# Two more weight slots, and the second mixer's sums made by TensorE, in a two-layer hybrid trunk

## The chip, the cores and the metric

One Trainium2 chip, all 8 of its cores, each running the same program on its own chunk of 64 frames with no traffic between cores. The time is that of the slowest core, in device microseconds. TensorE (PE) multiplies, VectorE (DVE), ScalarE (ACT) and GpSimd (POOL) do the rest, SyncE (SP) issues the weight transfers.

## What is computed

Two layers. Each is half a SwiGLU feed-forward, a mixer, and half a SwiGLU feed-forward, each behind an RMS norm. The mixer is what the change touches:

```
proj = h @ w_in[i]                      # conv a|b, q, k, v, gate logits
u = a * sigmoid(b)
u = depthwise causal conv of u, 31 taps, + conv_b
u = silu(layer_norm(u, ln_g, ln_b))     # mean and variance over 1024 channels
y_a = u @ conv_w_out
q, k = rms_norm per head
y_b = window_sink_attention(q, k, v) @ attn_w_out
merged = sigmoid(g_A) * y_a + sigmoid(g_B) * y_b
h_res = h_res + merged @ w_out
```

x is 512 frames of 1024 channels, with 16 learned meta tokens in front; the feed-forward is 2816 wide. All in float32.

## The kernel before, in words

Channels lie on the 128 partitions, in `KD` = 8 tiles; tokens are the columns. A core works on its own chunk and what that needs of earlier ones, so the columns shrink: 208 in the first stage, 144 in the middle, 64 at the end. In the second mixer the conv input has 94 columns, the keys 144 and the rest 64.

The work is a list of 215 units (`UNITS`), in one fixed order that every engine follows. A unit is one weight transfer (1 MB, or 0.69 MB for half of a feed-forward's output) and the products on it. Each layer's mixer (`MIXER`) has `glu` 0 to 3, `k`, `glu` 4 and 5, `q` 0 to 3, `v`, `glu` 6 and 7, `gate` 0 to 7, then `att`, `conv` and `merge`, four of each. Behind it comes the second feed-forward, 22 units `in` and then `out` or, at the very end, 11 units `last`.

**Weight slots.** The transfers are issued by SP in the units' order, each into a slot that an earlier unit has left (semaphore `used`). `list_slots` makes the ring: 10 slots at first, and `MORE_AFTER` names units after which memory of earlier buffers becomes a further slot: three after the first feed-forward, four after the first mixer's conv, one and one in the third feed-forward's output. So a load waits for the unit 17 places ahead in the middle of the program and 19 in the second mixer.

**The conv.** Four of the eight tiles are convolved by VectorE (`taps`, L1412, one instruction a tap, the partial sum in PSUM), four by ScalarE and GpSimd together: ScalarE scales a shifted input (`scale_taps`, L807, into one of four `tapped` buffers), GpSimd adds it (`convolve`, L559). `TAPS_PER_STEP` and `SCALED_PER_STEP` say how many taps stand in each unit's step. When the conv is done, GpSimd adds the eight tiles into `acc` (`add_mean`, L546); one product with `ones` sums over partitions (`stat`, L1145); VectorE subtracts the mean (`centre`, L1464); ScalarE squares (`centred_squares`, L818); GpSimd adds; again `stat`; ScalarE takes the root (L709), VectorE inverts and scales, ScalarE applies Silu into `y` (L825), and `conv` 0 multiplies it.

**Rows.** In the second mixer q and gate units (`PAIRED`) and att, conv and merge units (`BY_TOKEN`) have the tokens as the stationary side. Their results are rows: ScalarE copies them out of PSUM into `ev` (L647 scaled, L642), TensorE transposes them (L980, L968) one unit later (`turn_unit`), and VectorE takes them (`take`; L1497 for q, L1500 for gate, L1507 for att and conv). The attention goes by four head groups here, one step each: `scores` on TensorE, `row_max` (L1442) on VectorE, `exps` (L728) on ScalarE, `normalise` (L1458) on VectorE, `turn` (L1226) on TensorE, `take_turned` on ScalarE, `mix_values` on TensorE. The activations that write `bait` (L943, L946) have no use but that ScalarE loads the table of a later function early.

Of the kernel before, what the change touches and what calls it, by code (L numbers as in the profile page):

```python
# [35 lines left out]
P = 128  # L36
# [81 lines left out]
def list_units():  # L118
# [19 lines left out]
    for l in range(DEPTH):  # L138
        feed_forward(2 * l)
        for kind, i in MIXER:  # L140
# [86 lines left out]
ADDS = KD - 1  # L227
SQUARED = [name for name in SUMS if name[0] != "mean"]
# [9 lines left out]
def build(nc, x, norm_gains, params, qk_gain, sinks, key_mask, token_mask, full, halves_w, out):  # L238
    ctx = ExitStack()
    with ctx:  # L240
# [31 lines left out]
        head_ones, head_cols = sb("head_ones", [P, P]), sb("head_cols", [P, 2])  # L272
# [15 lines left out]
        ao1, early = sb("ao1", [P, KD, CHUNK], at=last), ExitStack()  # L288
        ksq1 = sb("ksq1", [P, 2, WM], at=early)
        early.close()  # L290
        gates1 = sb("gates1", [P, 2, KD, CHUNK], at=last)
        more_wts = [sb(f"slot_h{n}", [P, BLOCKS, P], at=last) for n in range(4)]
        last.close()
        more_wts = more_wts[1:] + more_wts[:1]
        ao, gates = [ao0, ao1], [gates0, gates1]
# [4 lines left out]
        sb("below_ptb", [P, 2 * KF * NT + 4 * NT - 2 * P])  # L300
        ptb = sb("ptb", [P, 2, P])
# [5 lines left out]
        pw, pta = sb("pw", [P, 2, 2, PAD + KEYS]), sb("pta", [P, 2, P])  # L307
        v1, v2 = sb("v1", [P, NKV * HD]), sb("v2", [P, NKV * HD])

        def mixer_buffers(l, at):  # L310
            w, wc, wk, wm = width(GLU_COLS[l]), CONV_W[l], width(KEY_COLS[l]), width(MIX_COLS[l])
            wu = WU if l == 0 else w
            shapes = (("glu", [P, 2, 2, w]), ("gtanh", [P, 2, w]), ("ub", [P, U_SLOTS, wu]), ("cv", [P, KD, wc]),
                      ("kraw", [P, 2, wk]), ("ksq", [P, 2, wk]), ("kstd", [P, 2, wk]), ("kn", [P, 2, wk]),
                      ("kswap", [P, 2, wk]), ("tapped", [P, TAPPED, wc]), ("qb", [P, NKV, wm, 2]),
                      ("qsq", [P, NKV, wm, 2]))
            made = [ksq1 if name == "ksq" and l else sb(f"{name}{l}", shape, at=at) for name, shape in shapes]
            return MixerBuffers(*made, sb(f"y{l}", [P, KD, wm], at=at) if l == 0 else made[3])

        wide = ExitStack()  # L320
        mb = [mixer_buffers(0, wide)]
        wide.close()
# [3 lines left out]
        mb.append(mixer_buffers(1, ctx))  # L326
        ev = sb("ev", [P, 2, 2 * P])
        more_wts[3:3] = [sb(f"slot_m{n}", [P, BLOCKS, P]) for n in range(3)] + [slot_x]
        over_inner = ExitStack()
        more_wts.insert(7, sb("slot_g", [P, BLOCKS, P], at=over_inner))  # L330
        over_inner.close()
        gu, sg, kmask = sb("gu", [P, 2, 2, NT]), sb("sg", [P, 2, NT]), sb("kmask", [P, 2, KEYS])
# [1425 lines left out]
```

## Time and profile before

| | us |
|---|---|
| median of the runs | 793.21 (792.24 to 793.70) |
| the profiled execution | 793.16 |
| its span on the slowest core (6) | 791.6 |
| spans of the 8 cores | 786.7 to 791.6 |
| TensorE busy | 755.2 (95%) |
| VectorE, ScalarE, GpSimd busy | 311.0, 301.3, 179.3 |
| weight queue's share of 16 DMA engines | 80.8% |

Times in the rows are counted from the span's start on core 6. The second mixer runs from 609 to 723, the feed-forward behind it to the end. A row of the timeline merges like instructions that follow each other; a float32 product of TensorE is two of its passes, so x64 is 32 products. PEclk is the granted clock of TensorE as a share of 2.4 GHz.

### The profile page before, as it was taken

What the parts mean: (1) busy time and instruction counts of PE and PEld (TensorE: products, weight loads), DVE (VectorE), ACT (ScalarE), POOL (GpSimd) and SP (SyncE); (2) the same over time, 40 slices, a digit from 0 to 9 for tenths busy, and PEclk for the clock granted to TensorE, in tenths of its full rate; (3) what the DMA queues carried; (4) which work ended last, traced back from release to release, by engine and by line L of the source; (5) the groups of instructions that cost most, each with busy time, mean ns of one, the idle gap of its engine ahead of it and who ended that gap; (6) DMA issues with size and microseconds to landing.
All of it is one profiled execution on the core that took longest, in us unless ns stands there. A gap on an engine that the chain in (4) does not pass through costs nothing.

```text
span 791.6 us, 18224 instructions; the slowest of 8 cores (786.7 to 791.6 us)
## 1 busy us (share of the span) xinstructions
PE 755.2 (95%) x6307; PEld 691.7 (87%) x6307; DVE 311.0 (39%) x779; ACT 301.3 (38%) x765; POOL 179.3 (23%) x389
## 2 busy tenths in 40 slices
PE   4899999999999999999999999999999978899997
PEld 4899999999998889999999999999999846477652
DVE  3888887762494894211111111111111364722100
ACT  5555665432677885111000002000000567863110
POOL 2211111220575564011111001111001253611000
PEclk9899999999999999999999999999999999999999
DMA  8999545898784456799856999955699999999995
GB/s 233 331 336 335 179 147 182 258 317 253 263 273 161 161 166 223 256 305 335 296 188 192 267 337 343 337 188 184 200 319 338 337 343 325 305 332 339 335 340 192
DMA packets 33758, 212.73 MB, mean 269 GB/s; under 512 B 5250, under 2 KB 5508, under 8 KB 12420
## 3 DMA queue, kind: packets, MB, share of 16 engines
q1 hardware_dynamic: 33348, 211.20, 80.8%
q8 instruction: 52, 0.85, 0.5%
q10 hardware_dynamic: 320, 0.36, 0.1%
q14 instruction: 38, 0.31, 0.1%
HBM read 210.92 MB, written 0.26 MB: 267 GB/s over the span
## 4 chain that ended last, share of the span: by engine, by line
PE 82%; ACT 5%; issue 4%; DVE 4%; POOL 2%; DMA 1%; ACTq 0%; DVEq 0%; SPq 0%; POOLq 0%
PE po L961 33%; PE pscore L961 11%; PE po L1080 6%; PE ptr L961 5%; PE pscore L1080 5%; PE pscore L1023 5%; PE po L1082 3%; PE ptr L1048 2%; PE pscore L1082 2%; ACT tapped L807 2%; PE ptr L1080 2%; PE pscore L993 2%; POOL acc L546 1%; DMA resid<-in_x 1%; PE ptr L1082 1%
## 5 line engine op out<-in xcount | busy, mean ns | idle before, releaser
L559 POOL TENSOR_TENSOR cv<-cv,tapped 128x174 f32<-128x174 f32 (+1 forms) x240 | 98.5, 446 | 92.0 <-ACT tapped L807 91.2
L961 PE MATMUL po<-xg,wts 128*128 128x144 f32 (+2 forms) x608 | 84.7, 300 | 0.0
L1334 DVE TENSOR_TENSOR wlo<-wts,whi 128x2048 fp32r<-128x2048 f32 (+1 forms) x37 | 74.1, 2004 | 25.3 <-ACT whi L626 25.1
L961 PEld LDWEIGHTS po<-xg,wts 128*128 128x128 f32 x608 | 82.3, 190 | 0.8
L807 ACT ACTIVATE tapped<-ub,prm 128x174 f32<-128x174 f32 (+1 forms) x240 | 78.9, 387 | 4.8 <-POOL cv L559 2.2
L719 ACT ACTIVATE sg<-gu 128x144 f32<-128x144 f32 (+1 forms) x66 | 22.4, 342 | 142.7 <-DVE gu L1492 142.7
L626 ACT ACTIVATE whi<-wts 128x2048 fp32r<-128x2048 f32 (+1 forms) x37 | 62.5, 1688 | 24.0 <-PE po L1082 11.5
L1412 DVE SCALAR_TENSOR_TENSOR pstat<-ub,prm,pstat 128x174 f32<-128x174 f32 (+1 forms) x232 | 61.1, 339 | 0.5 <-DVE pstat L1412 0.4
L680 ACT ACTIVATE sq<-resid 128x144 f32<-128x144 f32 (+2 forms) x48 | 14.3, 323 | 123.4 <-DVE resid L1598 40.6
L1080 PE MATMUL po<-xw,whi 128*128 128x416 f32 x184 | 58.6, 380 | 2.8 <-DVE wlo L1343 2.8
L584 POOL TENSOR_TENSOR hp<-sg,gu 128x144 f32<-128x144 f32 x44 | 21.4, 489 | 150.8 <-ACT sg L719 150.8
L546 POOL TENSOR_TENSOR acc<-acc,sq 128x144 f32<-128x144 f32 (+3 forms) x48 | 31.1, 647 | 104.0 <-ACT sq L680 100.5
L1082 PE MATMUL po<-xw,wlo 128*128 128x208 f32 x184 | 48.6, 264 | 0.0
L961 PE MATMUL po<-xc,wts 128*128 128x144 f32 (+1 forms) x448 | 45.6, 274 | 0.0
L961 PEld LDWEIGHTS po<-xc,wts 128*128 128x128 f32 (+1 forms) x448 | 44.8, 175 | 0.3
L961 PE MATMUL pscore<-xc,wts 128*128 128x144 f32 x352 | 44.4, 286 | 0.0
L961 PEld LDWEIGHTS pscore<-xc,wts 128*128 128x128 f32 x352 | 43.7, 190 | 0.0
L1080 PEld LDWEIGHTS po<-xw,whi 128*128 128x128 f32 x184 | 35.8, 195 | 3.6 <-issue 3.2
L584 POOL TENSOR_TENSOR hf<-sg,gu 128x208 f32<-128x208 f32 x22 | 15.7, 712 | 93.5 <-ACT sg L719 93.5
L1082 PEld LDWEIGHTS po<-xw,wlo 128*128 128x128 f32 x184 | 36.4, 198 | 0.0
L1492 DVE TENSOR_TENSOR gu<-po,rms 128x288 f32<-128x288 f32 x20 | 9.2, 458 | 69.2 <-PE po L961 69.2
L1080 PE MATMUL pscore<-xw,whi 128*128 128x416 f32 x112 | 34.5, 370 | 0.0
(291 smaller groups left out, 1457.3 us busy)
## 6 DMA issues: line engine op xcount, KB each, us to landing
wts<-in_full SPq DMA_DIRECT2D x110, 1024.0 KB, 12.7
slot_h<-in_full SPq DMA_DIRECT2D x28, 1024.0 KB, 13.4
wts<-in_halves_w SPq DMA_DIRECT2D x35, 704.0 KB, 4.2
slot_m<-in_full SPq DMA_DIRECT2D x18, 1024.0 KB, 12.0
slot_x<-in_full SPq DMA_DIRECT2D x6, 1024.0 KB, 15.9
slot_m<-in_halves_w SPq DMA_DIRECT2D x6, 704.0 KB, 5.5
slot_g<-in_full SPq DMA_DIRECT2D x4, 1024.0 KB, 16.1
slot_h<-in_halves_w SPq DMA_DIRECT2D x5, 704.0 KB, 4.2
```

Source lines behind the costliest of these rows:

```text
L546: tt(acc[:, 0:w], first if m == 1 else acc[:, 0:w], tile, ALU.add).then_inc(acc_done, 1)
L559: tt(mb[l].cv[:, j, 0:w], mb[l].cv[:, j, 0:w], mb[l].tapped[:, n % TAPPED, 0:w], ALU.add).then_inc(tap_added, 1)
L584: tt(dst, sg[:, n % 2, 0:w], gu[:, n % 2, 1, 0:w], ALU.mult).then_inc(h_done, 1)
L626: func(whi[:, s % SPLIT_SLOTS, 0:w.blocks, :], weights(u)[:, 0:w.blocks, :], ACT.Copy).then_inc(hi_done, 1)
L719: func(sg[:, n % 2, 0:w], gu[:, n % 2, 0, 0:w], ACT.Silu).then_inc(silu_done, 1)
L807: func(mb[l].tapped[:, n % TAPPED, 0:w], src, ACT.Identity, scale=scale).then_inc(tap_scaled, 1)
L961: ins = mm(dst[f, :], weights(u)[:, b, f], operand(k), start=begin and n == 0, stop=last and n == len(blocks) - 1, skip_group_check=True)
L1023: ins = mm(pscore[r, p % 2, 0:2 * P], normed(norm_of(w), k, cols(MINE)), wt, start=k == 0, stop=k == KD - 1, skip_group_check=True)
L1080: mm(dst[:, 0:2 * c], whi[:, s, b, :], operand[:, k, 0:2 * c], start=begin, stop=False, skip_group_check=True)
L1082: ins = mm(dst[:, 0:c], wlo[:, s, b, :], operand[:, k, 0:c], start=False, stop=last, skip_group_check=True)
L1334: tt(wlo[:, s, 0:n, :], weights(u)[:, 0:n, :], whi[:, s, 0:n, :].bitcast(F32), ALU.subtract)\
L1412: tap_step[j] = step(stt(partial, src, scale, partial, ALU.mult, ALU.add))
```

## The change

What it does, part by part:

- **Slots.** `MORE_AFTER` gets a fifth slot after the first mixer's conv and loses the one at the end of the third feed-forward's output. The first two `glu` units of the second layer (`ONCE`) get slots of their own, used once and loaded without waiting for one. There are 21 slots instead of 19. For this the second mixer's buffers (`first1`, `ao1`, `gates1`) move in memory, `head_ones` is filled in the first mixer and no longer at the start, and the clearing of `pw`'s edges comes one unit later in the second layer.
- **Taps.** The tables of taps per step become one per layer; the first layer's is unchanged, the second's has fewer taps in the early steps of VectorE, and fewer per step on ScalarE.
- **Gate rows.** ScalarE's scaled copy of gate rows to `ev` goes to VectorE (semaphore `gate_rows`); the q rows stay.
- **Sums.** In the second layer mean and variance are each summed by eight products of `ones` with the tiles themselves (`sums_of_tiles`) instead of seven additions on GpSimd and one product. All eight squares have room at once (`squared`). The mean's products stand behind `att` 0 and not ahead of it, the variance's behind `att` 2 and not `att` 1. The `Sqrt` bait stands behind the last gate's tanh.
- **First mixer.** GpSimd's additions of tiles 2 and 3 to the mean stand among its last taps and not behind them.

```diff
-CONV_AFTER, MEAN_AFTER, VAR_AFTER = ("gate", KD - 1), ("gate", KD - 1), ("att", 1)
+CONV_AFTER, MEAN_AFTER, VAR_AFTER = ("gate", KD - 1), ("gate", KD - 1), (1, 2)
-TAPS_PER_STEP = {"glu": 10, "k": 10, "q": 8, "v": 10, "gate": 10}
-SCALED_PER_STEP = {"glu": 8, "k": 8, "q": 6, "v": 10, "gate": 7}
+TAPS_PER_STEP = ({"glu": 10, "k": 10, "q": 8, "v": 10, "gate": 10}, {"glu": 5, "k": 5, "q": 8, "v": 8, "gate": 9})
+SCALED_PER_STEP = ({"glu": 8, "k": 8, "q": 6, "v": 10, "gate": 7}, {"glu": 7, "k": 8, "q": 6, "v": 8, "gate": 6})
...
-MORE_AFTER = ((UNIT_OF["out", 0, KD - 1, 1],) * 3 + (UNIT_OF["conv", 0, KD // 2 - 1, 0],) * 4
-              + (UNIT_OF["out", LAST - 1, 0, 1], UNIT_OF["out", LAST - 1, KD - 1, 1]))
+MORE_AFTER = ((UNIT_OF["out", 0, KD - 1, 1],) * 3 + (UNIT_OF["conv", 0, KD // 2 - 1, 0],) * 5
+              + (UNIT_OF["out", LAST - 1, 0, 1],))
+ONCE = tuple(UNIT_OF["glu", DEPTH - 1, i, 0] for i in range(2))
...
+        if u in ONCE:
+            s = SLOTS + len(MORE_AFTER) + ONCE.index(u)
+        else:
+            s = SLOTS + MORE_FROM.index(u) if u in MORE_FROM else ring.pop(0)
+            ring.append(s)
...
+SUMMED_BY_PE = (("mean", DEPTH - 1), ("var", DEPTH - 1))
...
+                    if (j, k) == (POOL_TILES[3], CONV_K // 2) and ("mean", l) not in SUMMED_BY_PE:
+                        add_mean(l, 2, 4)
...
+            def sums_of_tiles(name, w):
+
+                l = name[1]
+                if name[0] == "mean":
+                    pe.wait_ge(conv_done, len(DVE_TILES) * (l + 1))
+                for n, j in enumerate(MEAN_ORDER if name[0] == "mean" else range(KD)):
+                    if name[0] == "mean":
+                        if j in POOL_TILES:
+                            pe.wait_ge(tap_added, len(ADDED) * l + ADDED.index((j, CONV_K - 1)) + 1)
+                        src = mb[l].cv[:, j, 0:w]
+                    else:
+                        pe.wait_ge(sq_done, KD * SQ_OF[name] + j + 1)
+                        src = squared(l, j)
+                    ins = mm(pstat[:, 0:w], ones[:, :], src, start=n == 0, stop=n == KD - 1)
+                ins.then_inc(stat_ready, 1)
...
-                if (kind, i) == MEAN_AFTER and at:
+                if (kind, i, at) == ("att", 0, 1):
                     stat(("mean", at), CONV_W[at])
-                if (kind, i) == VAR_AFTER and at:
+                if (kind, i, at) == ("att", 2, 1):
                     stat(("var", at), CONV_W[at])
...
+                    if kind == "gate" and u in TOKEN_OF:
+                        n = TOKEN_OF[u]
+                        dve.wait_ge(used, u + 1)
+                        dve.wait_ge(rows_turned, n - 1)
+                        ts(ev[:, n % 2, :], row_sums(u), trms[:, 2:3], None, ALU.mult).then_inc(gate_rows, 1)
```

What stands in a row on TensorE from the last gate unit (`xc` times a slot) to the first conv unit (`cv`) of the second mixer, before (`ao` is an att unit, `ident,ev` a transpose of rows):

```order
L1007 MATMUL po<-slot_m,xc 64x256 x8
L1145 MATMUL pstat<-acc,ones 128x64
L993 MATMUL pscore<-slot_g,ao 64x128 x16
L980 MATMUL po<-ident,ev 128x128 x2
L993 MATMUL pscore<-slot_m,ao 64x128 x16
L1145 MATMUL pstat<-acc,ones 128x64
L968 MATMUL po<-ident,ev 128x128
L993 MATMUL pscore<-slot_x,ao 64x128 x16
L968 MATMUL po<-ident,ev 128x128
L993 MATMUL pscore<-wts,ao 64x128 x16
L968 MATMUL po<-ident,ev 128x128
L993 MATMUL pscore<-wts,cv 64x128 x16
```

And in the changed kernel:

```order
L1039 MATMUL po<-slot_h,xc 64x256 x8
L1025 MATMUL pscore<-wts,ao 64x128 x16
L1177 MATMUL pstat<-cv,ones 128x64 x8
L1012 MATMUL po<-ident,ev 128x128 x2
L1025 MATMUL pscore<-wts,ao 64x128 x16
L997 MATMUL po<-ident,ev 128x128
L1025 MATMUL pscore<-wts,ao 64x128 x16
L1177 MATMUL pstat<-sq,ones 128x64 x8
L997 MATMUL po<-ident,ev 128x128
L1025 MATMUL pscore<-slot_g,ao 64x128 x16
L997 MATMUL po<-ident,ev 128x128
L1025 MATMUL pscore<-wts,cv 64x128 x16
```

The single products on `acc` have become eights on `cv` and `sq`, each one att unit later.

ScalarE from the taps of gate 2 to the Silu of the conv (`cv` out of `cv`), before:

```order
L807 ACTIVATE tapped<-ub,prm 128x64 x7
L647 ACTIVATE ev<-po,trms 128x256
L807 ACTIVATE tapped<-ub,prm 128x64 x7
L789 ACTIVATE gates<-gates,prm 128x64 x4
L647 ACTIVATE ev<-po,trms 128x256
L818 ACTIVATE sq<-cv 128x64 x8
L943 ACTIVATE bait<-eps 128x1
L642 ACTIVATE ev<-pscore 128x128
L789 ACTIVATE gates<-gates,prm 128x64 x4
L642 ACTIVATE ev<-pscore 128x128
L709 ACTIVATE std<-pstat,eps 128x64
L946 ACTIVATE bait<-eps 128x1
```

And in the changed kernel:

```order
L833 ACTIVATE tapped<-ub,prm 128x64 x12
L815 ACTIVATE gates<-gates,prm 128x64 x4
L833 ACTIVATE tapped<-ub,prm 128x64 x13
L844 ACTIVATE sq<-cv 128x64 x8
L668 ACTIVATE ev<-pscore 128x128
L815 ACTIVATE gates<-gates,prm 128x64 x4
L958 ACTIVATE bait<-eps 128x1
L668 ACTIVATE ev<-pscore 128x128 x2
L735 ACTIVATE std<-pstat,eps 128x64
L975 ACTIVATE bait<-eps 128x1
L851 ACTIVATE cv<-cv,prm 128x64 x8
```

Here 13 taps stand behind the tanh of gates 4 and 5 where the squares stood, the copies to `ev` of gate rows are gone, and the `Sqrt` bait is the last function ahead of `std` but for copies.

VectorE from the read of `v` to the second head group's score maximum (`smax`), before:

```order
L1625 TENSOR_SCALAR v<-po,trms 64x256
L1626 TENSOR_SCALAR v<-po,trms 80x256
L1384 TENSOR_TENSOR glu<-po,rms 128x188
L1442 TENSOR_REDUCE smax<-pscore 128x2
L1444 TENSOR_TENSOR negm<-smax,nqr 128x2
```

And in the changed kernel:

```order
L1680 TENSOR_SCALAR v<-po,trms 64x256
L1681 TENSOR_SCALAR v<-po,trms 80x256
L1464 SCALAR_TENSOR_TENSOR pstat<-ub,prm,pstat 128x64 x8
L1436 TENSOR_TENSOR glu<-po,rms 128x188
L1494 TENSOR_REDUCE smax<-pscore 128x2
```

Eight taps have come in between.

## Rows read from the trace of the kernel before

**Rows 1.** Waits of TensorE: who waited for whom, us in total, times, longest
```profile
PE po L980 <- ACT ev L647: 6.1, 3, 5.0
PE pstat L1145 <- POOL acc L546: 5.7, 2, 2.9
```

**Rows 2.** Timeline of SP and TensorE: start, us, instruction, count, idle before
```profile
674.96 7.27 SPq L516 DMA_DIRECT2D wts<-in_full  x3
683.63 0.33 SPq L516 DMA_DIRECT2D slot_h<-in_full  x1
...
750.65 1.66 SPq L516 DMA_DIRECT2D wts<-in_full  x1
...
778.70 7.04 PE L1048 MATMUL ptr<-wts,hs 128*64 128x512 f32 x32
```

**Rows 3.** DMA issues of 674:676, then of 750:752; last number us to landing
```profile
wts<-in_full SPq DMA_DIRECT2D x1, 1024.0 KB, 6.6
...
wts<-in_full SPq DMA_DIRECT2D x1, 1024.0 KB, 32.1
```

**Rows 4.** Stretches: us, busy PE, PEld, DVE, ACT, POOL, PEclk, DMA share, GB/s
```profile
640.10:643.50 3.40, 0.12 (x1) 0.15 (x2) 3.00 (x15) 3.40 (x13) 3.40 (x13) 1.00 1.01 362
643.50:646.90 3.40, 3.40 (x16) 1.77 (x17) 2.86 (x14) 3.09 (x13) 3.09 (x12) 0.50 1.02 358
691.30:694.70 3.40, 0.87 (x12) 0.83 (x14) 0.35 (x3) 0.40 (x1) 1.58 (x5) 1.00 0.99 316
694.70:698.10 3.40, 3.40 (x32) 2.74 (x28) 0.79 (x7) 2.88 (x9) 1.91 (x7) 0.50 1.01 337
```

**Rows 5.** Timeline of TensorE, a q unit and a gate unit
```profile
643.87 3.44 PE L1007 MATMUL po<-wts,xc 128*64 128x256 f32 x16
...
666.17 1.95 PE L1007 MATMUL po<-slot_h,xc 128*64 128x256 f32 x16
```

**Rows 6.** Timeline of ScalarE, the taps ahead of the first `ev`
```profile
639.04 3.83 ACT L807 ACTIVATE tapped<-ub,prm 128x64 f32<-128x64 f32 x14
```

**Rows 7.** Timeline of VectorE, from the key norm's taps to the second `smax`
```profile
635.19 2.04 DVE L1412 SCALAR_TENSOR_TENSOR pstat<-ub,prm,pstat 128x64 f32<-128x64 f32 x10
...
660.06 0.48 DVE L1626 TENSOR_SCALAR v<-po,trms 80x256 f32<-80x256 f32 x1
660.47 0.34 DVE L1384 TENSOR_TENSOR glu<-po,rms 128x188 f32<-128x188 f32 x1
661.10 0.46 DVE L1442 TENSOR_REDUCE smax<-pscore 128x2 f32<-128x288 f32 x1 [0.30 <-PE pscore L1205]
```

**Rows 8.** Timeline of ScalarE, last gate steps
```profile
686.36 1.85 ACT L807 ACTIVATE tapped<-ub,prm 128x64 f32<-128x64 f32 x7
...
690.24 1.05 ACT L789 ACTIVATE gates<-gates,prm 128x64 f32<-128x64 f32 x4
```

**Rows 9.** Timeline of GpSimd, last taps and the mean
```profile
686.90 4.10 POOL L559 TENSOR_TENSOR cv<-cv,tapped 128x64 f32<-128x64 f32 x14 [0.72 <-ACT tapped L807]
690.96 2.62 POOL L546 TENSOR_TENSOR acc<-acc,cv 128x64 f32<-128x64 f32 x6
```

**Rows 10.** Timeline of TensorE: head sums, mean, att 0, variance, conv 0, a merge
```profile
651.20 1.05 PE L1175 MATMUL pov<-head_cols,qsq 128*128 128x2 f32 x8
...
693.83 0.41 PE L1145 MATMUL pstat<-acc,ones 128*128 128x64 f32 x2 [2.83 <-POOL acc L546]
694.17 3.21 PE L993 MATMUL pscore<-slot_g,ao 128*64 128x128 f32 x32
...
699.90 0.43 PE L1145 MATMUL pstat<-acc,ones 128*128 128x64 f32 x2
...
705.17 2.50 PE L993 MATMUL pscore<-wts,cv 128*64 128x128 f32 x32 [0.17 <-ACT cv L825]
...
720.88 2.08 PE L961 MATMUL po<-gates,slot_h 128*64 128x64 f32 x64
```

**Rows 11.** Timeline of ScalarE, the root of the variance
```profile
701.16 1.28 ACT L709 ACT_TABLE_LOAD   x1
702.45 0.31 ACT L709 ACTIVATE std<-pstat,eps 128x64 f32<-128x64 f32 x1
```

More of the change, by code:

```diff
@@ L227 @@
 ADDS = KD - 1
+SUMMED_BY_PE = (("mean", DEPTH - 1), ("var", DEPTH - 1))
+ADDS_BEFORE = [ADDS * sum(name not in SUMMED_BY_PE for name in SUMS[:q]) for q in range(len(SUMS) + 1)]
 SQUARED = [name for name in SUMS if name[0] != "mean"]
@@ L287, in build, with first_buffers, query_buffers @@
         last.close()
[L288 to L292, printed above, removed]
+        def first_buffers(l, at):
+            w, wc, wk = width(GLU_COLS[l]), CONV_W[l], width(KEY_COLS[l])
+            wu = WU if l == 0 else w
+            shapes = (("glu", [P, 2, 2, w]), ("gtanh", [P, 2, w]), ("ub", [P, U_SLOTS, wu]), ("cv", [P, KD, wc]),
+                      ("kraw", [P, 2, wk]), ("kstd", [P, 2, wk]), ("kn", [P, 2, wk]), ("kswap", [P, 2, wk]),
+                      ("tapped", [P, TAPPED, wc]))
+            return {name: sb(f"{name}{l}", shape, at=at) for name, shape in shapes}
+        def query_buffers(l, at):
+            return {name: sb(f"{name}{l}", [P, NKV, width(MIX_COLS[l]), 2], at=at) for name in ("qb", "qsq")}
+        first1 = first_buffers(1, last)
         last.close()
-        more_wts = more_wts[1:] + more_wts[:1]
-        ao, gates = [ao0, ao1], [gates0, gates1]
+        sb("below_slots", [P, 3 * KD * WM], at=last)
+        more_wts = [sb(f"slot_h{n}", [P, BLOCKS, P], at=last) for n in range(3)]
+        last.close()
         with_low = ExitStack()
@@ L306, in build @@
         split.close()
[L307 to L322, printed above, removed]
+        once = ExitStack()
+        once_wts = [sb(f"slot_e{n}", [P, BLOCKS, P], at=once) for n in range(len(ONCE))]
+        once.close()
         rows_late = ExitStack()
@@ L459, in all_keys, with by_scalar @@
             return key_cols(l, *KEY_COLS[l])
+        def by_scalar(u):
+            return sum(UNITS[v].kind != "gate" for v in BY_TOKEN if v < u)
         def row_sums(u):
@@ L559, in convolve @@
                     tt(mb[l].cv[:, j, 0:w], mb[l].cv[:, j, 0:w], mb[l].tapped[:, n % TAPPED, 0:w], ALU.add).then_inc(tap_added, 1)
-                    if (j, k) == (POOL_TILES[1], CONV_K - 1):
+                    if (j, k) == (POOL_TILES[1], CONV_K - 1) and ("mean", l) not in SUMMED_BY_PE:
                         add_mean(l, 0, 2)
+                    if (j, k) == (POOL_TILES[3], CONV_K // 2) and ("mean", l) not in SUMMED_BY_PE:
+                        add_mean(l, 2, 4)
             def add_mean(l, first, end):
@@ L604, in _ @@
                         add_square(("norm", n), m, width(NORM_COLS[n]))
-                if (kind, i) == ("glu", 0):
+                if (kind, i) == ("glu", at):
                     pool.wait_ge(used, u + 1)
@@ L609, in _ @@
                     convolve(at)
-                if (kind, i) == CONV_AFTER:
-                    add_mean(at, 2, KD)
+                if (kind, i) == CONV_AFTER and ("mean", at) not in SUMMED_BY_PE:
+                    add_mean(at, 4, KD)
                     for m in range(KD):
@@ L942, in _ @@
                     centred_squares(at)
-                    func(bait[:, 2 * at:2 * at + 1], eps1[:, :], ACT.Sqrt)
-                if (kind, i) == VAR_AFTER:
+                    if (kind, at) not in PAIRED:
+                        func(bait[:, 2 * at:2 * at + 1], eps1[:, :], ACT.Sqrt)
+                if (kind, i) == ("att", VAR_AFTER[at % 2]):
                     root(("var", at), CONV_W[at])
@@ L986, in token_unit @@
                 pe.wait_ge(w_in[SLOT_OF[u]], 16 * USE_OF[u])
-                if n >= 2:
-                    pe.wait_ge(rows_out, n - 1)
+                if n >= 2 and UNITS[BY_TOKEN[n - 2]].kind != "gate":
+                    pe.wait_ge(rows_out, by_scalar(BY_TOKEN[n - 2]) + 1)
                 for k in range(KD):
@@ L1609, in _ @@
                         if at == 0:
+                            for h in range(2):
+                                for a in range(2):
+                                    nc.vector.memset(head_ones[HALVES[h], a * HD:(a + 1) * HD], float(a == h))\
+                                        .then_inc(heads_done, 1)
                             step(nc.vector.memset(mb[at].ub[:, :, U_META - TAIL:U_META], 0.0))
@@ L1643, in _ @@
                 if kind in TAP_STEPS:
-                    taps(at, inputs, TAPS_PER_STEP[kind] // 2)
+                    taps(at, inputs, TAPS_PER_STEP[at][kind] // 2)
                 if score is not None and kind != "v":
@@ L1652, in _ @@
                     centre(at)
-                if (kind, i) == VAR_AFTER:
+                if (kind, i) == ("att", VAR_AFTER[at % 2]):
                     scale_rows(at)
```

70 lines of the change are left out of this document (46 added, 24 removed).

## The prediction

> **What bounds the kernel now.** Start with the list of TensorE's waits. A wait for a weight transfer is not in it; the long ones of the second mixer are for ScalarE's `ev` (the row sums of a q or gate pair copied out of PSUM) and for GpSimd's last addition to `acc` [rows 1]. Then the weights. The last slot is filled by a transfer issued at 750.65 that lands 32.1 us later, at 782.8 [rows 2, 3]. The last four units run 7.04 us from 778.70, so the fourth starts at about 778.70 + 3 x 1.76 = 784.0 [rows 2]. The slack is 1.2 us. So more slots shorten nothing by themselves, while a mixer that got over 1.2 us faster would run into the transfers without them. The mark for all that follows is the first product of the conv projection, at 705.17 [rows 10]: behind it nothing is changed, so each microsecond it comes earlier is one off the end, while the weights keep up.
>
> The clock of TensorE is the third thing to see. Behind the waits that stand ahead of 643.87 and 693.83 the granted clock was 0.50 for 3.4 us (1.2 instead of 2.4 GHz) [rows 4]. One q unit then took 3.44 us instead of 1.95 [rows 5], the first att unit 3.21 [rows 10].
>
> **The change part by part.**
>
> *Slots.* In the second mixer's stretch the load of a unit waits for the unit 21 places ahead of it instead of 19, from `glu` 5 to `gate` 6, and again 19 from `gate` 7 on. Nothing waited for a load, so this is 0. As cover: two `glu` weights no longer wait for a slot. All landings move up some 6 us, until the queue runs dry around 675, where its loads again wait for gate units. The first load of `in`, issued at 674.96, landed 6.6 later, at 681.6 [rows 2, 3], and the 32 behind it took (782.8 - 681.6) / 32 = 3.16 each. The load of `in` 3, issued at 683.63 [rows 2], is then the last that finds the queue nearly empty: 5.5 us to land (my estimate, one less than with the load ahead of it that the first had), then 29 x 3.16, so the last lands at 780.8. Slack becomes about 3 us. That is enough for every case below. The moved `head_ones` memsets stand on VectorE in the first mixer, where TensorE runs without a gap, and in that mixer two GpSimd additions come earlier, ahead of a stat product that TensorE's own order times: 0.
>
> *First wait, for `ev`.* VectorE does 5 taps instead of 10 after the key norm; 10 take 2.04 [rows 7], so ScalarE gets the `glu` it waits for 1.0 earlier, and has 13 taps instead of 14 ahead of `ev` (14 take 3.83 [rows 6]): -1.3 in all, a wait of 3.7 instead of 5.0.
>
> *What takes it back.* The taps left out come later: 8 now stand on VectorE between `v` and the score maximum of the second head group. VectorE goes from `v` at 660.06 straight to `smax` at 661.10 [rows 7]. 8 x 0.20 = 1.6 more, less the 0.3 it now waits there: +1.3. The chain maximum, exponential, normalise, transpose is serial from there, so the attention ends where it did. Net 0.
>
> *Gate stage.* Four `ev` go from ScalarE to VectorE (0.45 each, as the read of `v` from PSUM: 0.48 [rows 7]). TensorE's two shorter waits for `ev`, 6.1 - 5.0 = 1.1 together [rows 1], go: the gate products end 1.1 earlier, at 689.9. But the path is not there; it is the taps of ScalarE and GpSimd. In this stage stood 42, and 49 stand now, since earlier steps have fewer. Of the last, 13 follow the last tanh of four (690.24, 1.05 us [rows 8]), which can start some 0.8 earlier, at 689.4. GpSimd lags ScalarE's first tap by 0.54 (686.36 against 686.90) and did 14 additions in 4.10 [rows 8, 9]: 689.4 + 1.0 + 0.5 + 13 x 0.293 = 694.7 for the last addition, against 691.0.
>
> *Mean by products.* GpSimd's six additions took 2.62 [rows 9]; they go, and eight products come. What does a product cost when eight follow each other? It is two passes, with 64 columns moved over 128 columns of weights. Lower bound: the merge products, 64 passes of 64-column weights in halves that run side by side, 2.08 us, so 0.065 per pair [rows 10]. Upper bound: the eight passes of L1175 over 1.05, 0.131 each. I take that row less the single stat product: (1.05 - 0.41) / 6 = 0.107 [rows 10], as its weights are 128 columns wide too; so 1.7 for eight, 0.64 for the three that stand behind the last GpSimd tile. The mean is then there at 694.7 + 0.1 + 0.64 + 0.15 = 695.6, against 694.24: +1.4.
>
> TensorE: Matmul & The Clock Gate of the Trainium skill (section on LDWEIGHTS) has a weight load take its columns / 1.2 ns whatever the contraction; an estimate by it is 16 x 107 = 1.7 us for eight. It speaks against the change: the `ones` are loaded again for each of the sixteen passes.
>
> *From mean to conv.* Before, TensorE went mean, att 0 (3.21), att 1, variance at 699.90 [rows 10], and ScalarE then loaded a table at 701.16 before `std` at 702.45 [rows 11]. Now att 0 stands ahead of the mean, and the variance behind att 2. From 695.6: transposes 0.35; att 1 2.0; a wait of 0.45, as `ev` of att 0 stands behind eight squares (2.0) on ScalarE; transpose 0.3; att 2 2.0; eight products 1.8: variance at 702.5. Then either TensorE (transpose 0.3, att 3 2.0, transpose 0.3: 705.1) or ScalarE (`std` at once, since its table is there; Silu table 1.28, first `y`: 704.9). The conv starts at about 705.1. **Sum: 705.1 - 705.17, so 0 within 0.1**, with -0.9 if a product costs the lower bound, +0.3 at the upper.
>
> A table load is 1.28 us in the rows, with the next function 0.01 behind it [rows 11]. The change saves two of four, 2.6 us of ScalarE, but not on the path, as the variance comes from TensorE's order. ScalarE: Activation LUTs of the Trainium skill (What ACT_TABLE_LOAD costs) adds a drain of 1.38 us; the trace shows none, and by the page the saving would be 5.3 us, equally off the path.
>
> The span was 791.6 and that execution 793.16; the median is 793.21, so a change of the span is one of the median: 793.2 - 0.1, and 0.1 more as the middle of the two bounds lies below 0. Forecast **793.0 us**.
>
> **The rivals.**
>
> *A, faster: the clock.* The first wait is 1.3 shorter; if the clock no longer falls there, q takes 1.95 instead of 3.44, and these 1.5 stay, as the chain behind is serial. With products at the lower bound it is -2.4, so 790.8; in the middle 791.3. For it: in the 3.4 us before the fall TensorE was busy only 0.12 [rows 4], and would be 1.4 now. Against it: three quarters of that wait is left.
>
> *B, slower: the clock at the mean.* TensorE still idles over 2 us from att 0 to the last tap. Before, the fall (0.87 busy in the 3.4 us ahead, then 0.50 [rows 4]) hit att 0, while ScalarE had the path, and cost next to nothing. Now TensorE's order has the path: att 1 takes 3.21 instead of 1.97, the transposes and products near it 0.3 more, +1.5: 794.7. It decides as soon as the clock falls between mean and variance. A second fall, in the attention that now waits 1.3 longer at one transpose, would bring 795.5.
>
> *C: the slots miss.* If loads landed as before, every gain over 1.2 would be lost: A gives 792.0 at best. Against it: no wait stands on a load, and the queue's own waits are for slots. Chance 0.03, within A's.
>
> **How the numbers follow.** About 0.2% (1.6 us) is what a measurement tells from no change. The forecast has 0.42 (all of it same); A 0.30, of which 0.25 lies under 791.6; B 0.18, of which half lies over 794.8; 0.10 for taps that end up to 3 us earlier than I worked out (0.07 under 791.6), or later (0.03 over 794.8). That gives faster 0.32, same 0.56, slower 0.12. The range takes in A at its best and B with its second fall: 790.4 to 795.3.
>
> **What would show it.** `ev` of the first q pair starts 1.3 earlier; eight taps stand between `v` and `smax`, and the second `pw` comes when it did; the last tap of GpSimd is 3 to 4 us later than 691.0 and the mean later than 694.24; eight products take 1.0 to 2.1; the conv starts within 1 us of where it did; the last weight lands some 3 us before its use. Most likely to be wrong: the end of the taps, which rests on three queues feeding each other, and whether the clock falls.

## The result

The changed kernel took 795.54 us (median of 7 runs, 794.64 to 796.09), the kernel before 793.39 beside it on the same chip (7 runs): ratio 1.0026, 95% interval 1.0017 to 1.0036. That is 2.1 us slower, 2.5 more than the 793.0 of the prediction, and outside its range (790.4 to 795.3) by 0.2. It is the side of rival B: 0.8 above its price of 794.7, and what it gives with a second fall of the clock, 795.5. The range was said to take in that case, but it ends 0.2 below it.

The profiled execution took 795.55, with a span of 794.0 on core 3. Spans and clocks of two of the eight cores:

```profile
core: us from the first to the last instruction, mean granted TensorE clock
...
core 2: 793.4 us, clock 0.984
core 3: 794.0 us, clock 0.982
...
```

The span of the slowest core is one draw of eight, and kernels here differ by 1 to 3 us. So four marks are read on each of the eight cores, as starts of instructions in TensorE's and ScalarE's timelines, and averaged: the first product of the second mixer (the first with 94 columns, at 606.8 before and 607.0 after), the first `ev`, the last transpose of `pw`, the first conv product. The columns of the table are the stretches from one mark to the next and from the last to the end of the span, in us, for all kernels of this study; the kernels e1 to e14 come below. (The expectations count the first stretch from an earlier place, some 46 us ahead of the mixer's first product: their 79.0 is the 32.8 of the table.)

| kernel | mixer start to first `ev` | to last `pw` transpose | to first conv product | to the end | ratio to before, 95% |
|---|---|---|---|---|---|
| before | 32.8 | 34.0 | 28.5 | 87.4 | 1 |
| after | 31.6 | 35.8 | 30.1 | 87.7 | 1.0026 (1.0017 to 1.0036) |
| e1 slots alone | 32.9 | 33.9 | 27.5 | 86.8 | 0.9988 (0.9977 to 0.9999) |
| e2 no TensorE sums | 31.9 | 35.2 | 32.0 | 87.8 | 1.0073 (1.0053 to 1.0093) |
| e3 slots and sums | 32.7 | 33.8 | 27.4 | 88.0 | 0.9998 (0.9987 to 1.0009) |
| e4 old tap tables | 32.5 | 34.0 | 25.9 | 88.1 | 0.9995 (0.998 to 1.001) |
| e6 no taps in step `v` | 31.8 | 33.5 | 27.9 | 87.8 | 0.999 (0.9978 to 1.0002) |
| e7 ScalarE's old table | 31.7 | 35.0 | 26.6 | 89.7 | 1.0007 (0.9993 to 1.002) |
| e8 mean behind att 1 | 31.9 | 35.2 | 30.3 | 87.7 | 1.0032 (1.0018 to 1.0047) |
| e10 e6 and e7 | 32.6 | 33.6 | 26.1 | 89.4 | 0.9981 (0.9969 to 0.9993) |
| e10 again (e14) | 31.7 | 34.2 | 26.1 | 90.0 | 0.9982 (0.997 to 0.9993) |
| e11 e10, old slots | 31.7 | 34.2 | 26.1 | 89.8 | 0.9988 (0.9975 to 1.0001) |
| e12 e10, shifted stream | 31.4 | 34.3 | 26.7 | 89.1 | 1.0009 (0.9982 to 1.0035) |
| e13 TensorE kept busy | 31.6 | 35.3 | 28.1 | 88.4 | 1.0023 (0.9996 to 1.0049) |

(e6, e7, e8 and e9 first ran on a chip on which the kernel before itself took 871 us; e6 to e8 were run again and stand here by that, two cores of the profile of e7 that were slowed in the same way are left out of its row, and of e9 only the place of a gap is used.) Stretches repeat within some 0.9 between two profiles of one kernel (e10, e14), so it is groups of kernels that tell.

The waits of TensorE after, against [rows 1]:

```profile
engine line waited for: us in total, times, longest us
...
PE ptr L1278 <- DVE pw L1510: 4.9, 5, 1.5
PE po L1012 <- ACT ev L673: 3.7, 1, 3.7
...
PE po L990 <- issue: 2.1, 2, 1.1
PE pstat L1177 <- POOL cv L583: 1.8, 1, 1.8
```

The first wait for `ev` is 3.7, and the two small ones are gone. The wait for GpSimd ahead of the mean is 1.8 instead of 2.83 [rows 10]. The waits for `pw` are 4.9 instead of 4.6, and those that the profile puts down to nothing 2.1 instead of 1.6. Taken together TensorE waits less than before, and yet the kernel is slower. The timeline of TensorE shows where, from att 0 to conv 0:

```profile
start us, us, engine line op out<-in xcount [idle before <-releaser]
...
688.50 1.92 PE L1025 MATMUL pscore<-wts,ao 128*64 128x128 f32 x32
690.35 1.10 PE L1177 MATMUL pstat<-cv,ones 128*128 128x64 f32 x8
693.22 1.94 PE L1177 MATMUL pstat<-cv,ones 128*128 128x64 f32 x8 [1.77 <-POOL cv L583]
694.96 0.63 PE L1012 MATMUL po<-ident,ev 128*128 128x128 f32 x2
695.52 3.68 PE L1025 MATMUL pscore<-wts,ao 128*64 128x128 f32 x32
699.13 0.48 PE L997 MATMUL po<-ident,ev 128*128 128x128 f32 x1
699.54 2.18 PE L1025 MATMUL pscore<-wts,ao 128*64 128x128 f32 x32
701.65 2.00 PE L1177 MATMUL pstat<-sq,ones 128*128 128x64 f32 x16
...
706.11 2.09 PE L1025 MATMUL pscore<-wts,cv 128*64 128x128 f32 x24 [0.19 <-ACT cv L851]
```

The same eight passes take 1.10 ahead of the wait and 1.94 behind it, and att 1 takes 3.68 where att 0 took 1.92. From att 1 to conv 0 there is no wait of TensorE over 0.2: its order is the path. The granted clock in this stretch (columns as in [rows 4]):

```profile
689.80:693.20 3.40, 1.65 (x20) 1.35 (x17) 0.28 (x1) 2.89 (x11) 3.40 (x13) 1.00 0.96 308
693.20:696.60 3.40, 3.38 (x20) 3.07 (x22) 1.32 (x9) 0.84 (x5) 0.15 (x1) 0.50 1.06 340
696.60:700.00 3.40, 3.40 (x31) 2.85 (x29) 0.37 (x2) 3.31 (x11) 0.00 (x0) 0.50 0.99 352
```

It is 0.50, that is 1.2 GHz, from 693.2 to 700. On all eight cores the clock falls at this place; before, it did on five of eight (cores 1 and 3 to 6). After, it stays at 0.50 for 6.8 us on cores 1 to 5 and for 3.4 us on cores 0, 6 and 7; from att 0 to conv 0 the first take 17.5 to 17.7, the others 16.1. Before, the fall hit att 0 while ScalarE had the path: from att 0 to conv 0 it was 10.8 to 11.0 on the cores with the fall and 10.8 to 10.9 on those without.

Ahead of it the steps went much as forecast. VectorE has the eight taps between `v` and the second maximum:

```profile
657.69 0.48 DVE L1681 TENSOR_SCALAR v<-po,trms 80x256 f32<-80x256 f32 x1
658.09 1.65 DVE L1464 SCALAR_TENSOR_TENSOR pstat<-ub,prm,pstat 128x64 f32<-128x64 f32 x8
659.65 0.35 DVE L1436 TENSOR_TENSOR glu<-po,rms 128x188 f32<-128x188 f32 x1
659.91 0.45 DVE L1494 TENSOR_REDUCE smax<-pscore 128x2 f32<-128x288 f32 x1
```

The last taps of GpSimd end at 693.35, 17.8 behind the start of the last `pw` transpose, where it was 14.4 before (core 6):

```profile
689.72 3.63 POOL L583 TENSOR_TENSOR cv<-cv,tapped 128x64 f32<-128x64 f32 x13 [1.12 <-ACT tapped L833]
```

And behind conv 0 stands something that the prediction had not looked for. Ahead of the very last pass of the last merge unit, TensorE waits for nothing that the profile shows:

```profile
722.07 2.08 PE L990 MATMUL po<-gates,wts 128*64 128x64 f32 x63
725.17 0.27 PE L990 MATMUL po<-gates,wts 128*64 128x64 f32 x1 [1.02 <-issue]
```

It does so on all eight cores, at the same pass, for 0.37 to 1.51 us.

### The profile page after: what moved, and what is told of

Read it like the earlier page. It is cut to its first block, busy times and chain, and to the rows that moved or that the text cites. A ratio compares the mean times of both kernels' runs of the same rounds, so it can differ in the third digit from the quotient of the medians.

```text
span 794.0 us, 18249 instructions; the slowest of 8 cores (788.2 to 794.0 us)
## 1 busy us (share of the span) xinstructions
PE 762.6 (96%) x6335; PEld 697.2 (88%) x6335; DVE 311.3 (39%) x783; ACT 298.1 (38%) x759; POOL 175.8 (22%) x375
## 4 chain that ended last, share of the span: by engine, by line
PE 84%; ACT 5%; issue 4%; DVE 4%; POOL 1%; DMA 1%; ACTq 0%; SPq 0%; DVEq 0%; POOLq 0%
PE po L990 33%; PE pscore L990 11%; PE po L1112 6%; PE ptr L990 5%; PE pscore L1112 5%; PE pscore L1055 5%; PE po L1114 3%; PE ptr L1080 2%; PE pscore L1025 2%; PE pscore L1114 2%; ACT tapped L833 2%; PE ptr L1112 2%; PE po L1160 1%; DMA resid<-in_x 1%; PE ptr L1114 1%
## 5 line engine op out<-in xcount | busy, mean ns | idle before, releaser
L990 PE MATMUL po<-xc,wts 128*128 128x144 f32 (+1 forms) x576 | 56.4, 273 | 0.0
L990 PEld LDWEIGHTS po<-xc,wts 128*128 128x128 f32 (+1 forms) x576 | 55.4, 172 | 0.4
L570 POOL TENSOR_TENSOR acc<-acc,sq 128x144 f32<-128x144 f32 (+3 forms) x42 | 29.1, 694 | 104.8 <-ACT sq L706 102.1
L990 PE MATMUL po<-hp,wts 128*128 128x144 f32 x352 | 43.8, 286 | 0.0
L990 PEld LDWEIGHTS po<-hp,wts 128*128 128x128 f32 x352 | 43.4, 190 | 0.0
L610 POOL TENSOR_TENSOR hf<-sg,gu 128x208 f32<-128x208 f32 x22 | 16.9, 769 | 89.4 <-ACT sg L745 89.4
L990 PE MATMUL pscore<-xc,wts 128*128 128x144 f32 x288 | 36.3, 286 | 0.0
## 6 DMA issues: line engine op xcount, KB each, us to landing
slot_m<-in_full SPq DMA_DIRECT2D x22, 1024.0 KB, 12.9
slot_x<-in_full SPq DMA_DIRECT2D x5, 1024.0 KB, 12.9
```

What stands on the lines that cost most here:

```text
L570: tt(acc[:, 0:w], first if m == 1 else acc[:, 0:w], tile, ALU.add).then_inc(acc_done, 1)
L610: tt(dst, sg[:, n % 2, 0:w], gu[:, n % 2, 1, 0:w], ALU.mult).then_inc(h_done, 1)
L990: ins = mm(dst[f, :], weights(u)[:, b, f], operand(k), start=begin and n == 0, stop=last and n == len(blocks) - 1, skip_group_check=True)
```

## Experiments

**Theories.** T: the new tap tables lose the time, since they leave more taps for the end and make the mean late. P: the products and the new order lose it, by the clock (rival B). I: the gap in the last merge unit belongs to a place in TensorE's instruction stream. First the change is taken apart.

**e1, the slots alone.** The kernel after with the old tables, `ev` of the gates on ScalarE, GpSimd's sums and the old order. The memory layout and two early additions to `acc` stay as after:

```
-SUMMED_BY_PE = (("mean", DEPTH - 1), ("var", DEPTH - 1))
+SUMMED_BY_PE = ()
-..., {"glu": 5, "k": 5, "q": 8, "v": 8, "gate": 9})
+..., {"glu": 10, "k": 10, "q": 8, "v": 10, "gate": 10})
```

> The kernel before with the two more weight slots and their memory layout alone (old tap tables, gate ev on ScalarE, sums by GpSimd, old order). If slots and loads cost nothing, as predicted: 793.4, and the marks averaged over the cores stay: first q ev 79.0 us after the mixer's first product, first conv product 62.6 after that, within 0.3. Rival (loads moved together, or the layout, disturb TensorE): at least 1 us of the 2.1 lost is seen here, 794.4 or more.

Measured: 0.9988, 791.99 us in the median: if anything faster, and not slower. The marks say what it is: the stretch with the mean is 1.0 shorter. Two of GpSimd's six last additions now stand ahead of the last taps, and the wait on core 0 is 1.9 instead of 2.8:

```profile
PE pstat L1189 <- POOL acc L569: 1.9, 1, 1.9
```

In the changed kernel they are gone from the second mixer, so this gain belongs to e1 alone, and the prediction's 0 for the additions of the first mixer is not touched by it. Slots and layout cost nothing.

**e2, no TensorE sums.** `SUMMED_BY_PE = ()` and the old order; tap tables and gate `ev` as after.

> The kernel after with GpSimd's additions and the old order in place of the TensorE sums; taps and gate ev stay as after. Theory T (the tap tables lose the time: 49 taps are left for the gate stage instead of 42, so GpSimd's last tap comes 4.2 later): last tap at 692.0 as after, 6 additions 2.6, mean at 694.9, att 0 behind it, first conv product 11 to 12 later, near 706, so 797 (slower than after). Theory P (the products and the new order lose it, by the clock that falls in the wait for the mean): the first conv product back near 702.5 and 793.5.

Measured: 1.0073 (798.49, three runs), conv at 705.0 on average. TensorE waits 6.8 for the last addition:

```profile
695.17 0.66 PE L1193 MATMUL pstat<-acc,ones 128*128 128x64 f32 x2 [6.79 <-POOL acc L570]
695.76 3.68 PE L1022 MATMUL pscore<-wts,ao 128*64 128x128 f32 x32
```

Theory P as written falls: without the products it is slower still. The tables, with the gates' `ev` on VectorE, cost 4.5 us here (e2 against e1, 32.0 against 27.5 in the third stretch), and the products and the order give back 1.9 of that.

**e3, slots and sums; e4, after with the old tables.** e3 undoes tables and gate `ev`, e4 the tables alone.

> Slots and TensorE sums with the new order; old tap tables, gate ev on ScalarE. Theory T: last tap near 687.8 as before, under att 0, so the mean is there 2 us earlier than before, no clock fall there, first conv product near 700.5, 791.8 plus up to 0.8 if TensorE still stalls ahead of the last merge product (theory I: this stall belongs to a place in its instruction stream, and 28 more products are ahead of it). Theory P: 795 as after less the attention's 0.9, 794.5.

> The kernel after with the tap tables of before alone. Theory T: wait for the first ev back at 5.0, attention 34.0 instead of 35.8 from the first ev to the last pw turn, last tap at 688 or earlier, first conv product 701 to 702, 792.5. Theory P: att 1 at the half clock still, first conv product 704, 795.

Measured: e3 0.9998 (792.78), e4 0.9995 (792.03). In both, the last tap ends under att 0, and no core's clock falls between 686 and 700; e4 on core 0:

```profile
688.58 1.92 PE L1025 MATMUL pscore<-wts,ao 128*64 128x128 f32 x32
690.42 2.00 PE L1177 MATMUL pstat<-cv,ones 128*128 128x64 f32 x16
692.26 0.39 PE L1012 MATMUL po<-ident,ev 128*128 128x128 f32 x2
692.58 1.97 PE L1025 MATMUL pscore<-wts,ao 128*64 128x128 f32 x32
```

The conv comes 3.3 earlier than before in e4 (698.9 against 702.2). So theory T holds: the tables lose the time. What they save at the first `ev` is 0.9 (e4 against after, e1 against e2). Between e3 and e4 only the gates' `ev` differs: on VectorE it makes the third stretch 1.5 shorter, which the prediction had off the path. Both kernels give part of their gain back behind conv 0, of which more below.

**e6, no tap of VectorE in step `v`; e7, ScalarE's and GpSimd's table as before.** Each undoes one number or one row of the tables:

```
-{"glu": 5, "k": 5, "q": 8, "v": 8, "gate": 9}
+{"glu": 5, "k": 5, "q": 8, "v": 0, "gate": 9}
```

```
-{"glu": 7, "k": 8, "q": 6, "v": 8, "gate": 6}
+{"glu": 8, "k": 8, "q": 6, "v": 10, "gate": 7}
```

> The kernel after with VectorE's taps of the step v set from 8 to 0; all else as after. The prediction's step (these 8 taps stand ahead of the maximum of the second head group and lengthen the chain by 1.3): the wait for the first q ev stays 3.7, from that ev to the last pw turn it is 34.0 to 34.6 instead of 35.8, the gate stage starts 1.3 earlier, its length is set by ScalarE's and GpSimd's taps and stays, 794.2. Rival (the attention is longer by the half clock that now falls at the first ev, or by ScalarE's taps): 35.5 or more stays, 795.5.

> The kernel after with the tap table of ScalarE and GpSimd (7, 8, 6, 8, 6 a step) put back to 8, 8, 6, 10, 7; VectorE's table as after. If the 13 taps behind the last tanh make the mean late: GpSimd's last tap lies under att 0, TensorE does not wait for the mean, its clock does not fall there; from the last pw turn to the first conv product 26 to 27 instead of 30.1; the first ev 0.3 later. 792. Rival (the mean is late by VectorE's taps): 795.5 stays.

Measured: e6 0.999, e7 1.0007. e6 shortens the attention by 2.3, as the first theory says (1.3 had been forecast), and, unexpected, the third stretch by 2.2. Its waits ahead of the mean are 1.49 together, little less than 1.77, but lie in two pieces, and the clock does not fall on seven of eight cores. Core 2:

```profile
683.95 1.92 PE L1025 MATMUL pscore<-wts,ao 128*64 128x128 f32 x32
686.49 1.08 PE L1177 MATMUL pstat<-cv,ones 128*128 128x64 f32 x8 [0.62 <-POOL cv L583]
688.43 1.13 PE L1177 MATMUL pstat<-cv,ones 128*128 128x64 f32 x8 [0.87 <-POOL cv L583]
689.40 0.39 PE L1012 MATMUL po<-ident,ev 128*128 128x128 f32 x2
689.72 1.97 PE L1025 MATMUL pscore<-wts,ao 128*64 128x128 f32 x32
```

On the eighth (core 4) it falls at 690, for 3.4 us, and there att 0 to conv 0 takes 15.9 instead of 14.6 to 14.7: 1.2 for this fall. Why the waits split in e6 was not tried. e7 brings the conv as far forward as told (26.6 in the third stretch), but took 793.43 and not 792, since the last stretch is 1.9 longer than in e6 (89.7 against 87.8), as in e10 below.

**e8, the mean behind att 1.** One line of TensorE's order:

```
-                if (kind, i, at) == ("att", 0, 1):
+                if (kind, i, at) == ("att", 1, 1):
                     stat(("mean", at), CONV_W[at])
```

> The kernel after with the eight products of the mean behind att 1 instead of att 0 in TensorE's order: the work is the same, and att 1 fills the wait for GpSimd's last tap. Clock theory (the wait of 1.8 lets the clock fall, and att 1 and the products behind it run at half of it, on the path): no wait and no fall, att 1 takes 2.0 instead of 3.7, eight products 1.1 instead of 1.9, first conv product 1.7 to 2.5 earlier, 793.5. Rival (the path is ScalarE's, from the mean over the squares to the variance, or TensorE then waits for the squares and the clock falls there): the first conv product is not earlier than after by over 0.5, 795.5 or more.

Measured: 1.0032. The rival is right. (Its second half, the wait for the squares, was added after a first run of this kernel; before that run, the expectation was 793.5 with a rival that had only ScalarE's path in it, 795.) The wait for GpSimd goes, and another takes its place, behind ScalarE's squares; the clock falls there, on all cores. Core 1:

```profile
693.13 2.00 PE L1177 MATMUL pstat<-cv,ones 128*128 128x64 f32 x16
697.56 0.45 PE L997 MATMUL po<-ident,ev 128*128 128x128 f32 x1 [2.43 <-ACT ev L668]
697.93 3.18 PE L1025 MATMUL pscore<-wts,ao 128*64 128x128 f32 x32
```

**e13, TensorE kept busy in the wait.** This separates the late last tap from the clock. Six products that nobody reads are put where TensorE waits:

```
+                        if n == 4:
+                            for _ in range(6):
+                                mm(pov[:, 0:w], ones[:, :], mb[l].cv[:, MEAN_ORDER[0], 0:w], start=True, stop=True)
```

> The kernel after with six more products on ones (128 x 64, into a free PSUM tile that nobody reads) between the fourth and the fifth product of the mean, where TensorE waits 1.77 for GpSimd: 12 passes of 0.137 are 1.6 us. Clock theory: no fall there, att 1 takes 2.0 instead of 3.7, the other eight passes of the mean 1.1 instead of 1.9, the first conv product 2.0 to 2.5 earlier than after, 793.3. Rival (the wait is what costs, the clock's fall is hidden behind ScalarE's squares and ev): the first conv product as in after within 0.5, 795.5.

Measured: on seven of eight cores no fall, and there att 0 to conv 0 is 14.9, where after has 17.05 on average. On the eighth, with a fall of 3.4 us, it is 16.1. Core 0, the timeline and the stretch behind the mean's first half:

```profile
688.16 1.10 PE L1180 MATMUL pstat<-cv,ones 128*128 128x64 f32 x8
689.10 1.50 PE L1173 MATMUL pov<-cv,ones 128*128 128x64 f32 x12
691.04 1.13 PE L1180 MATMUL pstat<-cv,ones 128*128 128x64 f32 x8 [0.43 <-POOL cv L583]
692.00 0.39 PE L1012 MATMUL po<-ident,ev 128*128 128x128 f32 x2
692.32 1.97 PE L1025 MATMUL pscore<-wts,ao 128*64 128x128 f32 x32
```

```profile
692.50:695.90 3.40, 3.05 (x52) 2.72 (x52) 1.53 (x10) 3.08 (x14) 0.00 (x0) 1.00 1.03 328
```

Twelve useless passes take 2.0 us out of the mean stage, while the last tap stands where it did in after (17.6 behind the last `pw` transpose in both). This is rival B's mechanism, shown by itself. It is not the whole of the loss. e4, which has the same order of TensorE and the last tap early, takes 12.9 from att 0 to conv 0. Of the 4.2 by which after is longer, the fall is 2.2 and the late last tap 2.0. In the profiles the end is 2.3 earlier than after's on average (789.95 against 792.22). The runs show less: a median of 794.58 beside 793.73 for before, so 0.9 slower and not 2.1, with an interval that takes in both after and before (one of the twelve runs took 804.79). That the fall costs some 2 us at the conv is shown; how much of it reaches the end in every execution is not.

**e10, e6 and e7 together; e14, again; e11, with the old slots.** e10 also has 10 for VectorE's taps in a gate step. e11 puts back nine more slots instead of eleven, each from the unit it had before.

> The changes of e6 and e7 together on the kernel after (no tap of VectorE in step v, 10 instead of 9 in the gate steps; ScalarE's and GpSimd's table as before): the early first ev without the two prices. If both steps are as told and add up: first ev 78.5 after the mixer's first product, 34.0 from there to the last pw turn, 26 from there to the first conv product, so this lies at 699.0 where after has 704.5 and before 702.2 (averages over the cores); 791.0, faster than both. Rival (the weights end it: TensorE then waits for the last transfers of the last stage): 792 or more, with a wait on a slot in the last 15 us.

> e10 with the slots of before: nine more slots instead of eleven, each from the same unit on as before. The prediction puts the slots at 0 as long as nobody waits for a weight, and the slack of the last weight at 1.2 before. e10's conv starts 3.4 us before that of before (698.8 against 702.2, averages), so 2.2 of it would be lost to the transfers: from the start of the last stage to the end 71 instead of 69.8, 793.0. Rival (the loads are not bound by the slots then, but by the transfers' own rate): 791.4 as e10, within 0.3.

> e10 again, beside e11 and e12 on the same chip: 0.998 of before, 791.4, with a short wait on the last weights on most cores.

Measured: e10 0.9981 and 0.9982 (791.40 and 792.38), faster than both kernels, though by hardly more than can be told from no change; e11 0.9988. The marks add up as told: the conv starts 2.7 to 3.4 before that of before. But the last stretch takes 1.9 to 2.6 back. TensorE now waits for weights; e14:

```profile
PE ptr L1080 <- DMA slot_m<-in_full: 1.8, 2, 1.3
```

The last weight lands at 780.2 on average before, at 780.6 after, 779.1 in e1, 779.8 and 781.1 in e10 and e14, and at 781.0 in e11: whatever the slots, and however early the mixer is done. With the two more slots the 40th load from the last lands 7 us earlier (649.6 after, 656.9 before). But that lead is gone at the 32nd from the last, which lands at 682.8 after and 682.9 before: it is issued at about 676 in both, when a slot comes free, and the queue has little to do until then (its busy share on core 6 is 0.77 and 0.55 in the two stretches of 10 us from 660 on, where it was 0.98 in both before). From there on the landings lie 3.1 to 3.2 apart in before, after, e11 and e14. So behind 683 the queue's own rate is the limit, and the second half of e11's expectation is right: the slots carry 0.3 at most (the mean of the spans over cores and runs is 788.7 with the old slots in e11, 788.4 with the new in e14).

**e12 and e9, the stream of TensorE shifted.** e12 is e10 with 8 products at the program's start instead of 9, e9 is e4 with 5 instead of 9.

> e10 with 8 products at the program's start instead of 9, so the stream of TensorE is two records shorter ahead of the mixer. Theory I (a place in the stream): the gap ahead of the last merge product is gone on all cores, and stands on the first records of in 0, where TensorE waits some 0.4 for x; from the first conv product to the start of in 0 it is 18.3 instead of 19.5, and to the end 0.4 less in all. Rival: the gap stays ahead of the last merge product, 19.5.

> The kernel with the old tap tables, slots, TensorE sums and gate ev on VectorE (e4), and 5 products at the program's start (its warm-up) instead of 9. Theory I: the gap of 0.4 to 1.5 ahead of the last merge product belongs to a place in TensorE's instruction stream, at the 5874th matmul record; with 8 records fewer ahead it falls on the 8th record of in 0 of the last stage, and is not seen ahead of the last merge product on any core; conv 0 to in 3 takes 18.5 instead of 19.3. Rival (the gap belongs to the work: a buffer, a transfer, a port): it stays ahead of the last merge product. The time: 0.8 less than e4 by theory I if the first products are not slower, 0.5 or so more than that if they start at the lower clock.

Measured: counted from the program's start, the gap stands at pass 5874 in all kernels with the sums and an unshifted stream (5873 in e3), on six to eight cores each. In after that is the last merge pass; in e13, which has twelve more passes ahead, it is still 5874, twelve merge passes earlier. In e12, whose stream has two passes less there, the merge unit is whole, and the gap stands right behind it at pass 5873, on seven cores; core 1:

```profile
714.20 2.08 PE L990 MATMUL po<-gates,wts 128*64 128x64 f32 x64
717.91 0.33 PE L997 MATMUL po<-ident,ev 128*128 128x128 f32 x1 [1.62 <-issue]
```

In e9 it stands in `in` 0, at pass 5872, on all eight cores, for 0.3 to 1.2. The profile puts it down to VectorE's `xc`, but that was written at 729.56, 0.28 before the gap ends, and before runs through the same place without a wait on the cores that have no gap there:

```profile
728.56 0.65 PE L1055 MATMUL pscore<-wts,xc 128*64 128x256 f32 x4
729.84 2.38 PE L1055 MATMUL pscore<-wts,xc 128*64 128x256 f32 x20 [0.63 <-DVE xc L1414]
```

And in before, whose stream is 28 passes shorter there, four cores have a gap of 0.3 to 0.6 at pass 5875, inside `in` 0. A second such place is pass 4672 or 4673, in the first `glu` units, in every kernel. Others, of 0.2 to 1.3 and in some of the kernels and cores only, stand at 4798 and 4923, and at 5635 and 5754, so that neighbouring places lie 119 to 126 passes apart. So theory I holds as to the place. The shift did not hide the gap: e12 takes 19.5 from conv 0 to `in` 0, like e10, and not the 18.3 expected. What fills the gap is not settled; the page of the profile has two queues named instruction, and at this place the weight queue is full, but no run takes one of these away.

## Why the prediction was wrong, step by step

*Slots.* Right as to time (0, e1 and e11). Wrong in the working: the last landing was to come 2 us earlier, and it came 0.4 later on average. The rate of the last 29 loads was as told (3.14 against 3.16). The step that missed is the load of `in` 3, which was to find the queue nearly empty and land in 5.5: it took 8.2, as three loads that had waited for slots stood just ahead of it. The slack was 3.9 in after on average, because the mixer was later, where before had 1.7.

*First wait.* Right on core 3: 3.7. Over the eight cores it went from 4.8 to 3.9. From the mixer's start to the first `ev`, the five kernels with both new tables but for step `v` (after, e2, e6, e8, e13) average 31.75, and before, e1, e3 and e4 32.7: -0.95, against -1.3.

*What takes it back.* Right: eight taps stand where told, and the attention takes 35.4 in after, e2, e8 and e13, 33.9 in before, e1, e3 and e4: +1.4, against +1.3. The net of the two is some +0.5 where 0 was forecast.

*Gate stage.* Right: the last tap of GpSimd stands 3.5 later behind the last `pw` transpose (starts, 8 cores: 17.6 against 14.1), where 3.7 was forecast with that transpose unmoved.

*Mean by products.* The size was too low. Sixteen passes behind each other took 2.00, so 0.125 each and not 0.107, near the upper bound of 0.131: 0.4 for the 22 passes on the path. (The upper bound itself gives 22 x 0.024 = 0.5, and not the 0.3 of the prediction.) The rule of the Trainium skill (TensorE: Matmul & The Clock Gate, LDWEIGHTS) that a load takes its columns / 1.2 ns, 0.107 for 128, counts the load alone; the measurement is above it. The mean was there at 695.2 on core 3, against 695.6.

*From mean to conv.* This is the step that failed. The forecast had 9.5 us from the mean to the conv with att 1 and att 2 at 2.0 each, at the full clock. It was 10.9 on core 3, since the clock fell in the wait and att 1 took 3.68. In front of the mean the half-rate passes cost 0.8 more. The order forecast as the path was the path; that the clock would fall ahead of it was given 0.18 as rival B, for 1.5. It fell on eight cores of eight, and cost 2.0 (e13). The price of 1.5 was worked out from one stretch of 3.4 us at the half clock, and such a fall cost 1.2 in e6 and e13. On five cores the clock stayed down twice as long, and that cost 2.6 to 2.8 (17.5 to 17.7 against the 14.9 of e13). The chance was misjudged. The prediction itself left over 2 us idle at this place, and in before a wait of 2.83 let the clock fall on five cores of eight, of which [rows 4] show one. That the shorter wait of 1.8 let it fall on all eight could not be read from there.

*"Behind it nothing is changed".* False in two ways. Twenty-eight more passes moved the gap at pass 5874 out of `in` 0, where it was seen on four cores, into the 64-column passes of the merge, where it is on all eight: 0.8 more from conv 0 to the start of the last stage (19.3 against 18.55), 0.3 of it left at the end. That the gap is this 0.8 is borne out by the five cores of e3, e4, e6 and e10 on which none is seen there: they take 18.4 to 18.7 for the same stretch. And whatever makes the conv early by over some 2 us meets the weights.

*Rivals.* A did not happen: at the first `ev` the clock fell on all cores, as before. B did. Its second fall, in the attention, was nothing new: before had one there, which began between 664 and 671, on seven cores of eight. C, the weights, was given 0.03 and does not explain after, but it is what bounds e4, e7 and e10.

Sum of the marks, after against before: -1.2 + 1.7 + 1.6 + 0.3 = 2.4 for the averages of the two profiles, and 0.2 for a later mixer start, 2.6; the runs give 2.1.

## What to carry to other kernels

When an operation moves from a helper engine into TensorE's order, the order becomes the path, and a clock fall that cost nothing before is paid in full: look at every fall that the trace has under another engine's path, on all cores, and price it again for the new order. Here a wait shortened from 2.83 to 1.8 let the clock fall on more cores than before (eight instead of five); useless work in it kept the clock up on seven (e13). And moving a step's small operations to "a later step with room" has to be followed to the last of them: 8 taps in one step of a table were worth 2.9 us (1.0026 against 0.999, after and e6).

## What was not expected of the hardware

- A gap of 0.2 to 2.4 us in TensorE's stream at fixed counts of passes (4672 or 4673, and 5872 to 5875), for which the profile mostly names no releaser; it keeps its count when passes are added or taken away ahead of it (e9, e12, e13) and does not move with the work.
- Waits of 1.49 in two pieces left the clock at 1.00 on seven cores of eight (e6), one of 1.77 let it fall on eight of eight (after), and 0.43 behind busy passes on one of eight (e13). With TensorE's order on the path a fall of 3.4 us costs 1.2 (e6, e13) and one of 6.8 us 2.7 (after against e13).
- Two more slots put the weight loads 7 us ahead, and the lead was gone before the last 32: these land 3.1 to 3.2 us apart, and at the same time, with 19 or 21 slots.
- Eight passes on `cv` and `ones` take 1.10 at the full and 1.94 at the half clock, sixteen 2.00.
